# A level of the triangular inverse computes only its new columns, and joins two heads in one product

### Which function is being tuned?

```python
def step(s, inp):                       # s: 64 x 64 state of a head
    r_t, w_t, k_t, v_t, a_t, b_t = inp
    sa = jnp.einsum('bhvk,bhk->bhv', s, a_t)
    s = s * w_t[:, :, None, :] + sa[..., :, None] * b_t[:, :, None, :] + v_t[..., :, None] * k_t[:, :, None, :]
    return s, jnp.einsum('bhvk,bhk->bhv', s, r_t)
...
y, s = lax.scan(step, s0, xs, reverse=reverse)
```

### What does the change do?

The columns of y at a level fall in blocks of m, alternately kept and new. z is computed for the new blocks alone (32 of 64 columns in each head), w holds only these, the join makes only these, and ScalarE writes them into y, whose kept columns stay. For the join, w becomes block-diagonal over the two heads of a pair (zeros set once at the start), so that one product with 128 rows does both heads. The last level's w keeps full width, with the kept half of an identity written once. The masks follow the new order of columns.

```diff
-    for m in LEVELS:
-        between = (q // (2 * m) == t // (2 * m)) & (q // m != t // m)
-        parts[f"lev{m}i"] = between | (q == t)
+    for m in LEVELS[1:]:
+        x = t % (C // 2)
+        to = x // m * 2 * m + t // (C // 2) * m + x % m
+        between = (q // (2 * m) == to // (2 * m)) & (q // m != to // m)
+        parts[f"lev{m}"] = between | (q == to)
...
+    HC = C // 2
...
+    def new_columns(ap, l, d):
+        return ap.rearrange("p n (b i m) -> p n b i m", i=2, m=LEVELS[l])[:, :, :, 1 - d]
...
-            v.w = sb(nc, ctx, f"w{q}", [P, 2, HP, C])
+            v.w = sb(nc, ctx, f"w{q}", [P, 2, HP, 2, HC])
+            last = sb(nc, ctx, f"w_last{q}", [P, (2 * HP + 1) * C])
+            v.last = last[:, 0:2 * W].rearrange("p (e j t) -> p e j t", e=2, j=HP)
+            v.last_new = last[:, :].rearrange("p (e x) -> p e x", e=2)[:, :, 0:W].rearrange("p e (j t) -> p e j t", j=HP)[:, :, :, 0:HC]
...
+            for v in group:
+                pool.memset(v.w[:, :, :, :, :], 0.0)
+                for e in range(2):
+                    kept = slice((1 - e) * HC, (2 - e) * HC)
+                    ins = pool.tensor_copy(v.last[:, e, :, kept], eye[:, :, kept].to_broadcast([P, HP, HC]))
+            ins.then_inc(zeroed, 1)
+            pool.wait_ge(zeroed, 2)
             pool.wait_ge(halved, 1)
...
                 act.wait_ge(pe_done[s % 2], at("pe", s, f"d{l}"))
-                for i in range(2):
-                    ins = act.activation(v.y[:, i::2, :], heads(v.Q[i][:, 0:W]), ACT.Copy)
+                for d in range(2):
+                    ins = act.activation(new_columns(v.y[HALVES[d], :, :], l, d),
+                                         v.Q[1][HALVES[d], 0:W].rearrange("p (n b m) -> p n b m", n=NH, m=LEVELS[l]), ACT.Copy)
...
-                lev = g.c(f"lev{LEVELS[l]}i").unsqueeze(1).to_broadcast([P, HP, C])
                 dve.wait_ge(pe_done[s % 2], at("pe", s, f"z{l}"))
-                for i in range(2):
-                    ins = dve.tensor_tensor(v.w[:, i], heads(v.P[i][:, 0:W]), lev, ALU.mult)
+                src = v.bothP[:, :, 0:HP * HC].rearrange("p e (j t) -> p e j t", j=HP)
+                lev = g.c(f"lev{LEVELS[l]}").rearrange("p (e t) -> p e t", e=2).unsqueeze(2).to_broadcast([P, 2, HP, HC])
+                if l == LAST:
+                    ins = dve.tensor_tensor(v.last_new, src, lev, ALU.mult)
+                else:
+                    for par in range(2):
+                        ins = dve.tensor_tensor(v.w[HALVES[par], :, :, par], src[HALVES[par]], lev[HALVES[par]], ALU.mult)
...
-            dve.wait_ge(zeroed, 1)
+            dve.wait_ge(zeroed, 2)
...
-                            mm = pe.matmul(v.P[par][HALVES[d], j * C:(j + 1) * C], v.w[HALVES[par], d, j], v.t[HALVES[par], j, d],
+                            mm = pe.matmul(v.P[par][HALVES[d], j * C:(j + 1) * C], v.last[HALVES[par], 1 - d, j], v.t[HALVES[par], j, d],
                                            start=True, stop=True)
...
-                            mm = pe.matmul(v.P[d][HALVES[par], j * C:(j + 1) * C], v.ai[HALVES[d], 2 * j + par], v.y[HALVES[d], 2 * j + par],
-                                           start=True, stop=True)
+                            n = 2 * j + par
+                            mm = pe.matmul(v.P[1 - d][HALVES[par], j * HC:(j + 1) * HC], v.ai[HALVES[d], n],
+                                           new_columns(v.y[HALVES[d], n:n + 1, :], l, d), start=True, stop=True)
...
                 for j in range(HP):
                     for d in range(2):
-                        for par in range(2):
-                            mm = pe.matmul(v.Q[par][HALVES[d], j * C:(j + 1) * C], v.t[HALVES[par], j, d], v.w[HALVES[par], d, j],
-                                           start=True, stop=True)
+                        mm = pe.matmul(v.Q[1][HALVES[d], j * C:(j + 1) * C], v.t[:, j, d], v.w[:, 1 - d, j].rearrange("p i t -> p (i t)"),
+                                       start=True, stop=True)
                 mm.then_inc(pe_done[s % 2], 1)
...
-            pe.wait_ge(zeroed, 1)
+            pe.wait_ge(zeroed, 2)
```

More of the change, by code:

```diff
@@ L757, in _ @@
             step = Chain(pool, chain_p)
+            eye = g.c("eye").unsqueeze(1)
             for d in range(2):
@@ L761, in _ @@
             pool.wait_ge(zeroed, 1)
+            for v in group:
[5 more added lines that the diff above has]
+            pool.wait_ge(zeroed, 2)
             pool.wait_ge(halved, 1)
-            eye = g.c("eye").unsqueeze(1)
             def fade(s):
```

### Where does the old version spend its time?

The page is one execution under the profiler, slowest core; times in us unless marked ns, Lnnn a source line. Parts: engine busy times, 40 slices in busy tenths (PEclk is TensorE's granted clock), DMA queues, the critical chain, the costliest instruction groups (busy, mean ns, idle before and its releaser), DMA issues. The chain is left out here.

```text
span 2309.7 us, 50962 instructions
## 1 busy us (share of the span) xinstructions
PE 2067.8 (90%) x21422; PEld 1642.7 (71%) x21422; DVE 1554.5 (67%) x2268; ACT 1241.2 (54%) x2319; POOL 651.6 (28%) x463
## 2 busy tenths in 40 slices
PE   5999998589988888991899999999958999999989
PEld 3788887577877742780788888888747778866667
DVE  3666664688888746326699999999766846556531
ACT  5422222476766654432688888888545434357530
POOL 0000020566666500115022323313034455400011
PEclk8999999799999999995899999999979999999999
DMA  8222261222333148426699999999745364240032
GB/s 289 57 69 60 70 160 33 56 60 68 72 72 73 44 158 306 150 110 238 234 357 392 388 392 386 383 397 388 258 140 173 102 227 119 85 132 2 2 113 79
DMA packets 163503, 398.02 MB, mean 172 GB/s; under 512 B 13630, under 2 KB 57036, under 8 KB 163276
## 3 DMA queue, kind: packets, MB, share of 16 engines
q1 hardware_dynamic: 148780, 346.51, 42.6%
q0 software_dynamic: 12096, 44.05, 6.9%
q10 hardware_dynamic: 2400, 4.21, 0.5%
HBM read 347.01 MB, written 46.14 MB: 170 GB/s over the span
## 5 line engine op out<-in xcount | busy, mean ns | idle before, releaser
L1977 DVE TENSOR_TENSOR exp_w_lo<-mixT,exp_w_hi 128x2048 fp32r<-128x2048 f32 x124 | 278.8, 2286 | 23.3 <-ACT exp_w_hi L1934 23.2
L1934 ACT ACTIVATE exp_w_hi<-mixT 128x1024 fp32r<-128x1024 f32 x256 | 255.0, 1053 | 56.7 <-PE banks L1896 38.8
L2190 POOL TENSOR_TENSOR w_lo<-mixT,w_hi 128x512 fp32r<-128x512 f32 (+1 forms) x108 | 145.6, 1369 | 165.9 <-ACT w_hi L2266 163.1
L1896 PE MATMUL banks<-exp_w_hi,xsT_lo 128*128 128x512 f32 x512 | 161.0, 396 | 6.2 <-DVE xsT_lo L1981 6.2
L1896 PE MATMUL banks<-exp_w_lo,xsT_hi 128*128 128x512 f32 x512 | 159.5, 393 | 0.0
L1896 PE MATMUL banks<-exp_w_hi,xsT_hi 128*128 128x512 f32 x512 | 159.2, 392 | 0.0
L1864 POOL DMA_INDIRECT moe_rows<-exp_out,idxT x16 | 25.2, 1573 | 438.1 <-DVE exp_out L2036 438.1
L2248 PE MATMUL banks<-w_hi,h_lo 128*128 128x512 f32 (+1 forms) x320 | 123.1, 385 | 7.8 <-POOL w_lo L2190 5.3
L2248 PE MATMUL banks<-w_hi,h_hi 128*128 128x512 f32 (+1 forms) x320 | 120.1, 375 | 0.0
L2248 PE MATMUL banks<-w_lo,h_hi 128*128 128x512 f32 (+1 forms) x320 | 120.0, 375 | 0.0
L1849 POOL DMA_INDIRECT xs<-xn_rows,idxT x16 | 116.0, 7248 | 13.3 <-PE banks L1876 4.5
(11 more groups left out here) (398 smaller groups left out, 5706.5 us busy)
## 6 DMA issues: line engine op xcount, KB each, us to landing
mixT<-in_exp_w_up_dram SPq DMA_DIRECT2D x62, 1024.0 KB, 10.2
mixT<-in_exp_w_gate_dram SPq DMA_DIRECT2D x34, 1024.0 KB, 9.3
mixT<-in_exp_w_down_dram SPq DMA_DIRECT2D x32, 1024.0 KB, 9.0
mixT<-in_w_in_dram SPq DMA_DIRECT2D x96, 256.0 KB, 2.8
ada_w_second<-in_ada_w_dram SPq DMA_DIRECT2D x16, 1024.0 KB, 9.6
kaT<-in_exp_w_down_dram SPq DMA_DIRECT2D x16, 1024.0 KB, 7.1
exp_w<-in_exp_w_down_dram SPq DMA_DIRECT2D x16, 1024.0 KB, 7.4
kaT<-in_exp_w_gate_dram SPq DMA_DIRECT2D x15, 1024.0 KB, 10.7
```

The source lines that it names most:

```text
L1896: mm = pe.matmul(g.ps[bank + q][:, :], lhs[:, kk, :], wide[:, k, q * 512:(q + 1) * 512], start=(kk == 0 and p == 0), stop=(kk == KT - 1 an ...
L1934: last = act.activation(wh[:, n % RH, k, :], w[n % RING][:, k, :], ACT.Copy)
L1977: dve.tensor_tensor(wl[:, n % RH, :, :], w[n % RING], wh[:, n % RH, :, :], ALU.subtract).then_inc(lo_ok, 1)
L2190: pool.tensor_tensor(wl[:, q % SR, 0:width(q)], w[:, q % WR, 0:width(q)], wh[:, q % SR, 0:width(q)], ALU.subtract).then_inc(w_lo, 1)
```

### How long did it take before?

| | us |
|---|---|
| measured, median of 3 (lowest to highest) | 2314.47 (2310.71 to 2316.23) |
| the profiled execution | 2311.54 |
| its span | 2309.7 |
| TensorE busy | 2067.8 (90%) |
| VectorE busy | 1554.5 (67%) |
| ScalarE busy | 1241.2 (54%) |
| GpSimd busy | 651.6 (28%) |

### What happened to the run time?

Change in run time: -0.33%.

The changed kernel takes 2306.57 us (median of 14, 2298.82 to 2310.66), the kernel before 2313.60 (median of 14, 2307.89 to 2320.03): ratio 0.9967, 95% interval 0.9955 to 0.9978, so 7.0 us less.

What follows compares the result with a forecast made beforehand. TensorE was taken to set the recurrence's pace, busy 18.34 of 20 us a turn. Terms of -12 us (z), +2.4 (joins) and +3 (start) gave about -7 us, so 2307 us, between 2292 and 2321.

Steps and rivals of the forecast that it cites:

- Half the products of a join, the same time, +0.03 us: TensorE's joins, four a turn: eight 128-row products (0.54 us) replace sixteen 64x64 (0.51 us), giving back 2.4 us in all.
- The halved columns save 0.12 us a z, 12 us in all: TensorE's z, five a turn over twenty turns: streaming 32 columns, not 64, saves 0.12 us each of about 0.5 us.
- VectorE and ScalarE keep their times: Recurrence: 256 elements per partition in each instruction stay, on half the partitions, so 417 and 381 ns stay.
- Two fills and four copies put 3 us in front of the first logits: Start, where TensorE already waits 3.94 us for GpSimd's clearing: the added fills and copies cost about 3 us.
- The feared loss: Recurrence: 32-column products issue no faster, scattered runs lengthen the join-to-z chain; 2320 us; slower by over 0.2%: 0.18.

### Why the time was right and half of its sum was not

Forecast were 2307 us and 7 us gained; measured were 2306.6 and 7.0. The total agrees by luck: terms that missed (the saving in z by 9 us, and steps that grew and were not counted) cancelled against a gain that the forecast did not have. In the recurrence, TensorE works through one list of steps per chunk (a turn of about 20 us, twenty turns); z and join are two kinds of step in it, of sixteen small products each before the change.

**The main cause: TensorE has fewer instructions to load.** It was standing still for want of instructions, and four joins a turn, with half as many products, take 128 instructions out of some 1,250 (a product has four: two weight loads and two products in the trace). With the joins changed and z still streaming 64 columns the kernel took 2304.8 us, ratio 0.9973 (0.9960 to 0.9985) to before, nearly the whole gain of the change (0.9967). With z and w changed and the joins left alone it took 2312.6 us, ratio 1.0004 (0.9988 to 1.0021). Idle time of TensorE that ends just after a packet of instructions has landed fell from 33.7 to 14.9 us in 355 us of the stage with the change, stayed 34.2 us without the halved joins and was 14.1 us with them and z's 64 columns (about 11 us before and 7 after would lie there by chance). And a burst of 64x64 products that wait for nothing, put in behind the recurrence, stopped for 1.4 to 1.7 us after every 256 instructions, once under way, with packets 3.4 to 3.8 us apart: about 71 instructions a us were delivered. An undisturbed turn used 65 a us on average before and 58 after, and within a step of products on quadrants (those shown as 64*64) about 120 (64 records in 0.51 us; 122 in the burst). By the two traces the mean turn fell by 0.55 us although the undisturbed turn grew by 0.3; pauses and waits therefore shrank by some 0.85 us a turn.

**"Half the products of a join, the same time, +0.03 us": about right in size, and its worth was missed.** Sixteen products of 128 rows took 1.08 us in another step, the carry, and half of that gave the forecast 0.54 us for the new join, against 0.51. What a join takes depends on the step behind it: in front of the outputs and of the last level's products 0.51 us became 0.59 to 0.62, in front of the gram products, two joins of four in a turn, 0.62 stayed 0.61 to 0.62. That makes about 3 us over twenty turns, where 2.4 were forecast. Other steps grew with it: gram products in front of a z went from 0.85 to 0.94 us, twice a turn, and the z in front of the logits from 0.52 to 0.56. Both came with the joins changed and z still of 64 columns, and neither with the columns alone changed. The term that matters was left out: the forecast priced the array time of the products alone, and not that they are also instructions to be loaded. A pause of 1.69 us marked "issue" stood in the trace of the kernel before.

**"The halved columns save 0.12 us a z, 12 us in all": this step failed.** With the columns alone changed a z took 0.49 us against 0.52 in front of the logits and 0.60 against 0.63 in front of the transposes: 0.03 us, an estimated 3 us over 100 of them, and no gain in the time (ratio 1.0004). In the burst a packet's worth of products took 2.07 us with 32 columns and 2.10 with 64. The forecast named issue as a possible floor and then took half of the column saving all the same; nearly all of the time belongs to what does not shrink with the columns. It also put today's z at 0.5 us after the shape of the join, while four z of five in a turn took 0.62 to 0.63. In the burst 128 product records spread over quadrants started within 1.88 us with 64 columns, 14.8 ns apart on average, and within 1.85 us with 32, 14.6 ns apart: fewer columns bring next to nothing at this size.

**"VectorE and ScalarE keep their times": right.** 421 and 384 ns after, 417 and 381 before. The one VectorE instruction less at the last level has no visible share: with it put back the median was 2306.6 us, though that interval (0.9967 to 1.0002) is too wide to exclude a small one.

**"Two fills and four copies put 3 us in front of the first logits": right in kind, 2 us in size.** GpSimd in the changed kernel, at the start of the stage:

```profile
394.46 1.07 POOL L769 MEMSET sv<- 64x512 f32 x2 [50.39 <-POOLq L206]
395.59 0.53 POOL L773 MEMSET w<- 128x512 f32 x1
...
397.00 0.53 POOL L776 COPY w_last<-const 128x128 f32<-128x128 f32 x2
```

The start-up clearing took 3.07 us in place of 1.07, and TensorE's wait for it rose from 3.94 to 5.93 us.

**The feared loss** (no gain from z, longer chain from join to z, 2320 us) was half true. z gained 0.03 us apiece, and an undisturbed turn became 0.3 us longer, 19.1 to 19.4 us; the missing pauses outweighed it.

What stays open: why the join takes 0.61 us where sixteen such records at the pace of a long burst (29.2 ns each) would be 0.47, and why the z in front of the logits takes 0.56 us and the gram products in front of a z 0.94 in the changed kernel, with 32 or 64 columns, but 0.49 to 0.52 and 0.85 where z writes into the banks as before. The changed z takes its two banks in the other order, and so begins in the bank that the last gram product wrote; that this is the reason was not tested. The direct cause of the fewer pauses was not switched on by itself either: 128 waits added in a turn, meant to give the instructions back without array work, became some 64 instructions, cost 57.6 us by their own time and said nothing of loading.

### What carries over to other kernels?

Where a stage is made of very small products, count instructions a us beside array time, and look for idle time marked "issue" that ends 1.2 to 1.4 us after a packet of the instruction queue has landed, as in the burst here; the limit was about 71 a us there. Fewer, larger products can then win even when their array time is no shorter (0.61 us against 0.51 to 0.62 a join), and fewer columns in the same number of products win little (0.03 us in a step of sixteen). A forecast whose total is met can still have its terms wrong; the steps' own times in the trace after tell.

### What did the runs show that was not expected?

- TensorE's supply of instructions: packets of 16,384 bytes, one for each 256 instructions, came 3.4 to 3.8 us apart with the DMA queues otherwise empty; a burst that used 122 instructions a us for 2.1 us stood still for 1.4 to 1.7 us each time, once under way.
- A satisfied wait in TensorE's list is not free: instructions of two waits started 106 ns apart, seven times the 14.8 ns between quadrant product records, and 16 of them ahead of each join cost 0.72 us a join beyond what the products ahead covered.
- On four quadrants, 64x64 products with 32 and with 64 columns start at nearly the same pace, 14.6 and 14.8 ns a record.
- In the burst with pauses the granted clock was 1.00 from 866 to 886 us and 0.55 from 886 to 900, after TensorE had been busy 10.64 of the 20 us before; the pauses then shrank to 0.4 us, as the slower array used 256 instructions in 3.64 us and left more time for the next packet (these still started 3.6 to 4.0 us apart, from 887 to 902 us). Two stretches (start and end, length, busy time of products, weight loads, VectorE, ScalarE, GpSimd, granted clock, DMA) and a row of the timeline:

```profile
866.00:886.00 20.00, 10.64 (x656) 10.02 (x657) 0.00 (x0) 0.00 (x0) 0.00 (x0) 1.00 0.02 4
886.00:900.00 14.00, 12.28 (x496) 11.88 (x492) 0.00 (x0) 0.00 (x0) 0.00 (x0) 0.55 0.02 5
```

```profile
893.26 7.38 PE L1299 MATMUL banks<-const 64*64 64x32 f32 x256 [0.38 <-issue]
```
